# Prompt attention of a hybrid decoder: the order of the query-tile groups is changed

**Trace summary.** How to read it: one execution, slowest core, us unless ns; L and a number is a source line. 1 busy time by engine, 2 the same in 40 slices (tenths; PEclk the granted TensorE clock), 3 DMA queues, 4 the chain that set the end, 5 groups by cost and what they waited for, 6 DMA issues and landing times. The chain is left out here.

```text
span 3705.0 us, 46930 instructions
## 1 busy us (share of the span) xinstructions
PE 3454.2 (93%) x17812; PEld 2688.6 (73%) x17812; DVE 1857.1 (50%) x3945; ACT 776.4 (21%) x1588; POOL 327.2 (9%) x440
## 2 busy tenths in 40 slices
PE   6999899989879999999989998989898899999999
PEld 5876766656558887888868677566555688878887
DVE  4814524647445543555566155245574455345555
ACT  2322313136300001000033132221562000010000
POOL 0000012014520000000000000210345100000000
PEclk9999999979989999999989999989899999999999
DMA  4121254130452331222132113522206422312131
GB/s 150 38 82 47 68 180 139 52 137 2 150 158 91 91 90 47 91 80 97 40 106 74 69 49 106 161 101 80 103 1 194 137 77 83 91 69 87 62 119 42
DMA packets 217950, 337.09 MB, mean 91 GB/s; under 512 B 56614, under 2 KB 116754, under 8 KB 212986
## 3 DMA queue, kind: packets, MB, share of 16 engines
q1 hardware_dynamic: 198138, 276.27, 23.0%
q0 software_dynamic: 10176, 48.77, 3.9%
q10 hardware_dynamic: 9408, 8.98, 0.8%
HBM read 313.63 MB, written 37.10 MB: 95 GB/s over the span
## 5 line engine op out<-in xcount | busy, mean ns | idle before, releaser
L375 PE MATMUL pair<-hT,ring 128*128 128x260 f32 (+1 forms) x2112 | 485.1, 391 | 7.8 <-ACT obT L1150 5.9
L375 PEld LDWEIGHTS pair<-hT,ring 128*128 128x128 f32 (+1 forms) x2112 | 408.8, 194 | 77.9 <-issue 9.3
L527 DVE TENSOR_TENSOR arena<-arena,pair 128x260 f32<-128x260 f32 x490 | 188.9, 422 | 408.8 <-PE pair L485 407.7
L390 PE MATMUL pair<-ring,hT 128*128 128x512 f32 x640 | 282.8, 601 | 5.5 <-PEq L1393 5.5
L485 PE MATMUL pair<-hT,ring 128*128 128x260 f32 x1088 | 259.2, 392 | 6.7 <-DVE hT L684 3.8
L485 PE MATMUL pair<-hT,arena 128*128 128x260 f32 x1088 | 260.8, 383 | 1.2 <-DVE hT L508 1.2
L485 PE MATMUL pair<-oaT,arena 128*128 128x260 f32 x1056 | 253.6, 382 | 0.0
L485 PEld LDWEIGHTS pair<-hT,ring 128*128 128x128 f32 x1088 | 212.2, 196 | 42.1 <-issue 5.2
L390 PEld LDWEIGHTS pair<-ring,hT 128*128 128x128 f32 x640 | 122.1, 193 | 153.8 <-issue 153.3
L485 PEld LDWEIGHTS pair<-hT,arena 128*128 128x128 f32 x1088 | 206.6, 190 | 33.6 <-issue 2.0
L485 PEld LDWEIGHTS pair<-oaT,arena 128*128 128x128 f32 x1056 | 200.6, 190 | 30.8
(11 more groups left out here) (415 smaller groups left out, 5260.9 us busy)
## 6 DMA issues: line engine op xcount, KB each, us to landing
ring<-in_w_in_dram SPq DMA_DIRECT2D x38, 2048.0 KB, 8.3
ring<-in_w_ffn_gate_dram SPq DMA_DIRECT2D x10, 2048.0 KB, 8.0
ring<-in_w_ffn_up_dram SPq DMA_DIRECT2D x10, 2048.0 KB, 7.8
ring<-in_w_ffn_down_dram SPq DMA_DIRECT2D x8, 2048.0 KB, 7.8
out_s_win_kv_dram<-in_cache_win_kv_dram SPq DMA_DIRECT2D x2, 8176.0 KB
ring<-in_w_in_dram SPq DMA_DIRECT2D x64, 128.0 KB, 2.8
arena<-in_state_gla_dram SPq DMA_DIRECT2D x16, 512.0 KB, 5.1
out_s_gla_dram<-arena SPq DMA_DIRECT2D x16, 512.0 KB
```

Of the source, the lines that this page charges most:

```text
L375: last = pe.matmul(pair[o][0:m, half, 0:HA], lhs(k), rhs[:, k, half * HA:(half + 1) * HA], start=(k == 0), stop=(k == nk - 1))
L390: last = pe.matmul(big[0:rows, 0:w], hT[:, k, tt * P:tt * P + rows], slab[:, k, 0:w], start=(k == 0), stop=(k == KT - 1))
L527: dve.tensor_tensor(dst, a, step_bank(q, prod), op).then_inc(sem("st_sums"), 1)
```

**Timings so far.**

| | before |
|---|---|
| time, median of 3 runs | 3706.99 us (3703.66 to 3707.68) |
| the profiled execution's own time | 3707.0 us |
| its span in the profile | 3705.0 us |
| TensorE busy (matmul), share of the span | 3454.2 us, 93% |
| TensorE weight loads | 2688.6 us, 73% |
| VectorE | 1857.1 us, 50% |
| ScalarE | 776.4 us, 21% |
| GpSimd | 327.2 us, 9% |
| mean granted TensorE clock | 0.957 |

**Computes.**

```python
s = einsum('bqgpd,bngd->bgpqn', q, kc)                       # compressed keys (32 columns here)
p_cmp = masked_softmax(s - sl * dist, c_end <= q_pos)
o_cmp = einsum('bgpqn,bngd->bqgpd', p_cmp, vc)
...
s = einsum('bqgpd,bgqkd->bgpqk', q, kg)                      # selected blocks
p = masked_softmax(s - sl * dist, dist >= 0)
o_slc = einsum('bgpqk,bgqkd->bqgpd', p, vg)
s = einsum('bqgpd,bwgd->bgpqw', q, k_win)                    # sliding window
p = masked_softmax(s - sl * dist, mask)
o_win = einsum('bgpqw,bwgd->bqgpd', p, v_win)
return gates[..., 0:1] * o_cmp + gates[..., 1:2] * o_slc + gates[..., 2:3] * o_win
```

**Patch.** Two tiles now run interleaved: a group of the wider, then the group of the same branch of the narrower. The tile pairs are 2 with 1 (`gp` 0), 3 with 0 (`gp` 0), 3 with 0 (`gp` 1) and 2 with 1 (`gp` 1). The output banks are taken in the order in which the tiles start (`order`), and ScalarE moves a tile's bank out when that tile's last group is done (`ends`).

```diff
+        def groups_of(i, gp):
+            return [(i, gp, 0, 0)] + [(i, gp, br, pp) for br in (1, 2) for pp in range(2)]
+
         groups = []
-        for i in range(NT):
-            for gp in range(2):
-                groups.append((i, gp, 0, 0))
-                groups += [(i, gp, br, pp) for br in (1, 2) for pp in range(2)]
+        for wide, narrow, gp in ((2, 1, 0), (3, 0, 0), (3, 0, 1), (2, 1, 1)):
+            for x, y in zip(groups_of(wide, gp), groups_of(narrow, gp)):
+                groups += [x, y]
         NGR = len(groups)
+        order = [x[:2] for x in groups if x[2] == 0]
+        ends = {order.index(x[:2]): g for g, x in enumerate(groups) if x[2] == 2 and x[3] == 1}
...
-                    q = i * 2 + gp
+                    q = order.index((i, gp))
                     out = bank[4 + q % 2]
...
                 def out(q):
-                    i, gp = q // 2, q % 2
-                    act.wait_ge(sem("sa_pv"), 5 * q + 5)
+                    i, gp = order[q]
+                    act.wait_ge(sem("sa_pv"), ends[q] + 1)
...
-                    if g >= 5 and (g - 1) % 5 == 4:
-                        out((g - 1) // 5)
+                    for q in ends:
+                        if ends[q] == g - 1:
+                            out(q)
```

**Estimate beforehand.** TensorE was taken to set prompt attention's pace, so only its waits could change. About 10 us plus 1 to 2 us, less 4 to 5 us, was netted as 6 us a layer, 12 us in two: 3718 us, between 3702 and 3734.

**Effect.** Run time went up by 1.1%.

| | before | after |
|---|---|---|
| time, median | 3707.34 us (3703.66 to 3709.41) | 3746.53 us (3741.07 to 3754.34) |
| ratio to before | | 1.0108, 95% interval 1.0089 to 1.0128 |
| span of the profiled execution | 3705.0 us | 3739.1 us |
| prompt attention, first layer | 175.9 us | 197.9 us |
| prompt attention, second layer | 175.9 us | 185.7 us |

The kernel became 39 us slower. The profiled execution was the fastest of the changed kernel (3741.07 us); its span grew by 34.1 us, and the two attention stages, from the first score product to the end of the last output copy, grew by 22.0 and 9.8 us, so 31.8 of the 34.1 us lie in them.

The account below looks back on a forecast made before the run.

Parts of the forecast that it names:

- The adjacent compressed groups load VectorE with about 4 us each and add 1 to 2 us: Prompt attention, compressed groups side by side: VectorE's load of about 4 us each was to add 1 to 2 us a layer.
- a net 12 us: Both prompt attention layers: the added waits less what is given back, 6 us a layer, 12 us in two layers.
- The wait for ScalarE's copy: Alternating groups: 8.9 us per pair against 8.2 us of TensorE work, 0.7 us in eight widest-narrowest and seven middle pairs.
- The shorter drain and the vanished narrow run: Narrowest tile's waits and drain behind the widest, about 2 us each now: the change was to give back 4 to 5 us.
- The way to the other side: Lookahead keeps TensorE packed; narrow-tile waits and drain, 2 to 3 us a layer, vanish: 3701 us; over 0.2% faster had 0.12.

**Why the prediction was wrong.**

**Main cause.** The change puts the compressed groups (32 keys) of a wide and of a narrow tile directly one behind the other, so that TensorE gets two sets of 32-column scores with no wide scores between. With the second of them moved behind one wide group, four times a layer, and all else as in the change, the kernel took 3701.22 us in place of 3746.53. In the profiled executions that swap made the two attention stages 41.6 us shorter (197.9 and 185.7 us against 171.0 twice). By length times granted clock, some 31 us of that is clock (29.7 and 14.9 us lost at half clock in the change, 6.8 us a layer with the swap) and some 11 us waits. The mechanism: a compressed group gives TensorE only 32-column scores, and gives VectorE two serial chains, one of four operations and one of four to six, that hold up the bias, ScalarE's exponential and the copies behind them. With two in a row TensorE runs short products, waits up to 1.32 us for ScalarE's copy and up to 1.79 us for VectorE's read, and its granted clock falls from 1.00 to 0.50 for about 7 us at a time, five times in the first layer's stage. With VectorE's work on these groups cut by 1.3 us each and the order of the change kept, the clock stayed at 1.00 after its rise in the profiled execution, and the kernel took 3703.79 us.

Against the kernel before, the two stages grew by 31.8 us. Waits made about 19 us of that. The falls of the clock after the first 50 us of each stage cost about 26 us (147.9 x 0.12 and 135.7 x 0.06), and an earlier rise at its start gave back 12 us. These are estimates by length times clock, so they add up to 33 us and not exactly to 31.8.

**The direction was right, the size was not.** 3718 us was forecast, at most 3734; 3746.53 was measured. The forecast's own terms (10 us a layer, 1 to 2 more, 4 to 5 back) give 6 to 8 us a layer; it took the lower end, 6, which doesn't change the outcome.

**"The adjacent compressed groups load VectorE with about 4 us each and add 1 to 2 us" was the step that failed.** It named the right place and priced it as a plain wait. The swap that undoes the adjacency was worth 45 us in the whole kernel, some 21 us a layer in the profiled executions. The waits were in part what was forecast (19 us for both layers, against a net 12 us); the fall of the clock was not forecast at all. The sum took the clock as 0.50 at the start of the stage and 1.00 after it, as the kernel before shows, and never asked whether the change could bring it down again.

**The wait for ScalarE's copy was forecast at 0.7 us in 15 pairs, about 10 us a layer.** TensorE's transposes waited 9.8 us for it in the first layer, in 14 places, where before it was 1.0 us. The mechanism was right for the eight pairs of a widest and a narrowest group: 5.6 us forecast, 5.9 us measured. For the middle tiles it was wrong: 4.9 us forecast, and no wait but 0.25 us at the very end. That the total came out is luck: 3.6 us of it stand behind the first of two adjacent compressed groups, where none was forecast. And this wait was not what decided the outcome. With one swap per pair 8.3 us of this wait remained, and that kernel is faster than the one before.

**"The shorter drain and the vanished narrow run give back 4 to 5 us": mis-sized and misplaced.** TensorE's other waits inside the stage, 4.9 us before (1.6, 1.1, 0.9, 0.8 and 0.5), were 4.9 us after (3.9, 0.5 and 0.5): as much as went came back as new waits for VectorE to read the scores. What the new order does give back is clock at the start. The mean of the first 50 us rose from 0.69 to 0.76 and 0.86 in the two layers, which is 3.5 and 8.5 us. The alternating order with the compressed groups apart shows the same (0.86); the order of the kernel before with the compressed groups side by side, the narrowest tile first, does not (0.66). That the first tile's width is the reason was not tried by itself.

**The way to the other side, 3701 us by a lookahead that evens out the swings,** did not happen in the change. The swapped order lands on that time (3701.22 us), by another way: its waits for ScalarE's copy are still 8.3 us, and its half clock costs 6.8 us a layer in place of 15.8.

**What stays open.** Adjacent compressed groups without alternation cost nothing (3709.24 against 3708.51 us). There the groups beside them are of one width, so in the wide tiles TensorE has more work behind each, and its clock fell only at the second tile, once in each layer. That this cover makes the difference was argued from the timelines and not tried by itself. Nor was it shown what divides falls from no falls. Waits can't be all of it: in that fall TensorE was never idle by the profile, nor was it in the falls of the old order with added products. With the one swap it waited the same 1.32 us and the clock stayed. And in the second layer of the changed kernel's profiled execution the clock cost 14.8 us less than in the first, with the same instructions and nearly the same waits (9.8 us for the copy in both, 3.9 and 4.1 us for VectorE's read).

**What to carry to other kernels.**

When a change reorders work on the engine that sets the pace, price three things: the waits, the granted clock after those waits, and how soon the clock rises at the start of the stage. Here the second was the larger part of what a one-place swap took back. Items that are light for the pacing engine and serial for another one should not stand next to each other: put a heavy item between them. An order can be saved by its smallest detail, so before an alternation is dropped, look in the timeline for the one place where the clock falls.

**What the runs showed of the hardware.**

TensorE's granted clock fell from 1.00 to 0.50 within a stage in which it was idle for 1 to 2 us at a time and ran short products between. In another order it fell with no idle time at all: 1.00, 0.67 and 0.50 in three stretches of 2 us, each with 2.00 us busy, where two sets of 32-column scores stood close together. In the 10 us before one fall it was busy by the profile for 8.07 us, and in the fall itself for all 10:

```profile
876.00:886.00 10.00, 8.07 (x77) 6.07 (x73) 4.84 (x18) 4.33 (x15) 4.74 (x8) 0.99 0.01 2
886.00:896.00 10.00, 10.00 (x50) 5.38 (x48) 5.64 (x18) 3.18 (x8) 0.00 (x0) 0.67 0.00 0
```

So a full row of busy time can be the sign of the half clock: 50 instructions in the second row against 77 in the first. The Trainium skill (TensorE: Matmul & The Clock Gate, Part 1: The HAM clock gate) says that the throttled state is the default and that activity releases it, with an effective clock of 1.2 or 2.4 GHz. This trace agrees on the two levels, 0.50 and 1.00: a stretch of 2 us that holds no rise or fall reads one or the other. The clock also rose sooner when the stage began with a wide tile: 0.86 in the first 50 us in the alternating order with the compressed groups apart, against 0.69 with the narrowest tile first:

```profile
785.50:835.50 50.00, 49.12 (x324) 32.31 (x326) 34.83 (x121) 31.24 (x91) 19.09 (x32) 0.86 0.40 169
```
